# Whole-row modulation blocks, joint keys and values, row-block queries and a shuffled rotary in the front of an encoder layer

### What does this kernel compute?

```python
mod = jax.nn.silu(c) @ ada_w + ada_b
sh1, sc1, g1, sh2, sc2, g2 = jnp.split(mod[:, None, :], 6, axis=-1)
h = rms_norm(x, norm1_g) * (1 + sc1) + sh1
proj = h @ w_in
q = partial_rope(proj[..., OFF_AQ:OFF_AK].reshape(B, S, A_HEADS, A_HEAD_DIM), pos)
k = partial_rope(proj[..., OFF_AK:OFF_AV].reshape(B, S, A_KV_HEADS, A_HEAD_DIM), pos)
v = proj[..., OFF_AV:OFF_MQ].reshape(B, S, A_KV_HEADS, A_HEAD_DIM)
attn = windowed_gqa(q, k, v, attn_sink)
qk = jax.nn.silu(centred_dwconv(proj[..., OFF_MQ:OFF_MV], conv_w))
...
# partial_rope: of each head's 64 rows the first 16, as two halves x1, x2
rot = jnp.concatenate([x1 * cos - x2 * sin, x2 * cos + x1 * sin], axis=-1)
```

### What does the change do?

Block n of the modulation is now rows 256n to 256n+255 of both shift and scale (8 KB a row), so its four blocks add up in one PSUM bank, and the columns are turned once, scale first and then shift. Keys and values are one transfer. Queries are four pieces of 256 rows by 512 columns, and the four pairs of heads add up over the pieces in four banks; the split puts heads j and j+4 side by side. The order of loads is block 0, 1, 2, keys and values, block 3, two query pieces. The permutation product and ScalarE's copy are gone: VectorE reads the projection in PSUM, and its shuffle exchanges the halves. The low parts of the first two query pieces are made by GpSimd instead of VectorE. Rotations of the four query pairs stand together behind the fourth query piece.

```diff
             def load_first(n):
-                wide = first_blocks[n].rearrange("p (k i c) -> p k i c", k=KD, i=2)
-                for i in range(2):
-                    a = i * D + n * 2 * P
-                    sp.dma_start(wide[:, :, i, :], ada_w[0, :, a:a + 2 * P].rearrange("(k p) c -> p k c", p=P)
-                                 ).then_inc(first_landed[n], 16)
+                sp.dma_start(first_blocks[n].rearrange("p (k c) -> p k c", k=2),
+                             ada_w[0, 2 * n * P:(2 * n + 2) * P, 0:2 * D].rearrange("(k p) c -> p k c", p=P)
+                             ).then_inc(first_landed[n], 16)
+
+            def load_keys_values():
+                sp.dma_start(raw_ring[:, 0:2, :].rearrange("p s n -> p (s n)").rearrange("p (k c) -> p k c", k=KD),
+                             w_in[0, :, OFF_AK:OFF_AK + 2 * P].rearrange("(k p) c -> p k c", p=P)
+                             ).then_inc(landed[0], 16)
             load_first(0)
-            load_piece(("ak", 0))
             load_first(1)
-            load_piece(("av", 0))
+            load_first(2)
+            load_keys_values()
+            load_first(3)
             load_piece(("aq", 0))
-            load_first(2)
             load_piece(("aq", 1))
-            load_first(3)
+            def queries_out(piece):
+                j = piece[1]
+                wait_split(pe, piece)
+                w = split_piece(piece, 2)
+                for c in range(PAIRS):
+                    if j == 0:
+                        wait_bank(pe, f"raw{c + 1}")
+                    mm = split_product(bank(f"raw{c + 1}"), lambda a, k: w[a][:, k, c * P:(c + 1) * P],
+                                       lambda b, k: h_parts[b][:, 2 * j + k, :], 2, start=(j == 0), stop=(j == 3))
...
             def first_block(n):
...
-                w = first_blocks[n].rearrange("p (s g c) -> p s g c", s=4, g=4)
-                for s in range(4):
+                w = first_blocks[n].rearrange("p (k i g c) -> p k g i c", k=2, i=2, g=4)
+                for k in range(2):
                     for g in range(4):
-                        mm = pe.matmul(bank(name)[g * QUAD:(g + 1) * QUAD, 0:2 * P], cT[:, 2 * s + g // 2, :],
-                                       w[:, s, g, :], start=(s == 0), stop=(s == 3))
-                mm.then_inc(psum_full, 1)
+                        mm = pe.matmul(bank("first")[g * QUAD:(g + 1) * QUAD, :], cT[:, 2 * n + k, :], w[:, k, g, :, :],
+                                       start=(n == 0 and k == 0), stop=(n == 3 and k == 1))
+                if n == 3:
+                    mm.then_inc(psum_full, 1)
...
-            turn_tokens(0)
-            turn_tokens(1)
-            first_block(0)
...
+            for n in range(4):
+                turn_tokens(2 * n)
+                turn_tokens(2 * n + 1)
+                first_block(n)
+            turn_block(1)
             turn_block(0)
...
+            for k in range(KD):
+                columns_out(("ak", 0), range(k, k + 1))
+                columns_out(("av", 0), range(k, k + 1))
+            queries_out(("aq", 0))
+            queries_out(("aq", 1))
             def make_h(k):
-                act.wait_ge(scale1_ready, k // 2 + 1)
+                act.wait_ge(scale1_ready, 1)
+                wait_emptied(act, "column0")
             def rotate(n):
-                wait_emptied(dve, f"raw{n}")
+                wait_full(dve, f"raw{n}")
...
-                link(dve.tensor_tensor(two(rot[:, n, :]), two(raw[n % 2]), table("cos"), ALU.mult))
-                wait_full(dve, f"swap{n}")
-                link(dve.tensor_tensor(two(tmp[:, :]), two(bank(f"swap{n}")), table("sin"), ALU.mult))
-                emptied(dve.tensor_tensor(rot[:, n, :], rot[:, n, :], tmp[:, :], ALU.add))
-                wait_emptied(dve, f"swap{n}")
+                link(dve.tensor_tensor(two(rot[:, n, :]), two(bank(f"raw{n}")), table("cos"), ALU.mult))
+                half = ROPE_DIM // 2
+                lanes = list(range(half, ROPE_DIM)) + list(range(half)) + list(range(ROPE_DIM, 32))
+                emptied(dve.stream_shuffle(tmp[:, :], bank(f"raw{n}"), lanes))
+                wait_emptied(dve, f"raw{n}")
+                link(dve.tensor_tensor(two(tmp[:, :]), two(tmp[:, :]), table("sin"), ALU.mult))
+                dve.tensor_tensor(rot[:, n, :], rot[:, n, :], tmp[:, :], ALU.add).then_inc(rotated, 1)
+                dve.wait_ge(rotated, n + 1)
             for kind, what in STEPS:
-                if kind == "swap":
-                    rotate(what)
...
                 elif kind == "piece":
                     name, j = what
-                    if name == "mg":
+                    if (name, j) == ("aq", 3):
+                        for n in range(1, PAIRS + 1):
+                            rotate(n)
+                    elif name == "mg":
                         gates_apart()
```

More of the change, by code:

```diff
@@ L76 @@
 EARLY = {"ident": (0, 128), "maskL": (128, 256), "maskU": (256, 256), "cos": (512, 256),
-         "sin": (768, 256), "perm": (1024, 128), "pick": (1152, 2), "one": (1154, 1), "sum": (1155, 128)}
-EARLY_W = 1283
+         "sin": (768, 256), "pick": (1024, 2), "one": (1026, 1), "sum": (1027, 128)}
+EARLY_W = 1155
 LATE = {"tri": (0, 128), "ones": (128, 128), "iota": (256, 128), "iota4": (384, 4), "tokid": (388, 4),
@@ L130, in projection_steps @@
 def projection_steps():
-    steps, turn = [("swap", 0), ("values", None), ("swap", 1)], None
+    steps, turn = [("values", None)], None
     for name, j in PIECES[len(FIRST_PIECES):PIECES.index(("bg0", 0))]:
@@ L138, in projection_steps @@
             continue
[L139 to L142, removed]
+        if (name, j) == ("mq", 1):
             steps.append(("gates", None))
@@ L158, in finished_by @@
         return [(name, "v")] if j == KD - 1 else []
+    if name == "aq":
+        return [(f"raw{c + 1}", "v") for c in range(PAIRS)] if j == 3 else []
     if name in ("mv", "mo"):
@@ L168, in finished_by @@
         return [(f"bg{4 * int(name[2:]) + j}", "s")]
-    return [{"ak": ("raw0", "s"), "av": ("vT", "s"), "mg": ("gate_parts", "v"), "aq": (f"raw{j + 1}", "s")}[name]]
+    return [{"ak": ("raw0", "v"), "av": ("vT", "s"), "mg": ("gate_parts", "v")}[name]]
 SCORE_ORDER = (0, 2, 1, 3)
@@ L177, in list_groups @@
     turned = lambda *ks: [(f"xT{k}", "sv"[k % 2]) for k in ks]
[L178 to L181, removed]
+    g = [("cT", "s"), ("gainT", "v")] + turned(*range(KD)) + [("first", "v"), ("column1", "v"), ("column0", "v")]
     for piece in FIRST_PIECES:
@@ L184, in list_groups @@
     for kind, what in STEPS:
-        g += {"piece": lambda: finished_by(*what), "swap": lambda: [(f"swap{what}", "v")],
+        g += {"piece": lambda: finished_by(*what),
               "turn": lambda: [(f"turn{what}", "v")], "gateT": lambda: [("gateT", "s")],
@@ L214 @@
 BANK = {name: (n - 4) % BANKS for n, (name, _) in enumerate(GROUPS)}
-BANK.update({"cT": 2, "gainT": 3, "raw0": 0, "vT": 1, "raw1": 2, "raw2": 3})
+BANK.update({"cT": 2, "gainT": 3, "raw0": 0, "vT": 1})
 BANK.update({f"xT{k}": n for k, n in enumerate((0, 1, 2, 3, 4, 5, 4, 5))})
-BANK.update({f"first{n}": 6 for n in range(FIRST_BLOCKS)})
-BANK.update({f"column{n}": 7 for n in range(FIRST_BLOCKS)})
-PROJECTED = [name for name, _ in GROUPS[INDEX["raw2"] + 1:INDEX["score0.0"]]]
+BANK.update({"first": 6, "column0": 0, "column1": 7})
+PROJECTED = [name for name, _ in GROUPS[INDEX["vT"] + 1:INDEX["score0.0"]]]
 BANK.update({name: 7 - int(name[3:]) % 2 for name in PROJECTED if name.startswith("ada")})
-BANK.update({name: (n + 5) % 6 for n, name in enumerate(n for n in PROJECTED if not n.startswith("ada"))})
+BANK.update({name: (n + 1) % 6 for n, name in enumerate(n for n in PROJECTED if not n.startswith("ada"))})
 BANK.update({"turn4": 5, "gateT": 5, "mv0": 0, "mv1": 1, "mv2": 3, "mv3": 4,
@@ L328, in const @@
             return early[:, a:a + w]
-        ident, perm = const("ident"), const("perm")
+        ident = const("ident")
         rows = slot3[0:M_HEADS, 0:2048].rearrange("p (g t) -> p g t", g=4)
@@ L349, in hybrid_layer @@
         row_terms = g1b[:, :, :].rearrange("p r d -> p (r d)")[:, 0:5 * 256].rearrange("p (s n) -> p s n", s=5)
-        raw = [pTflat[:, n * 512:(n + 1) * 512] for n in range(2)]
         vT = pTflat[:, 1024:1536]
@@ L448, in hybrid_layer @@
         scale1_ready = sem("scale1_ready")
+        first_out = sem("first_out")
+        rotated = sem("rotated")
         h_made = sem("h_made")
@@ L526, in hybrid_layer @@
             at = slot_of(piece)
-            slot_count[at] = slot_count.get(at, 0) + 16 * (2 if piece[0] == "aq" else 1)
+            slot_count[at] = slot_count.get(at, 0) + (16 if piece != ("av", 0) else 0)
             piece_landed[piece] = slot_count[at]
+        piece_landed[("av", 0)] = 16
         first_blocks = [slots45[:, 0, :], slots45[:, 1, :], rot_pT[:, 0:4096], slot3[:, :]]
@@ L535, in raw_piece, with source_of, split_steps @@
```

(182 more changed lines are left out.)

### Where does the old version spend its time?

How to read it: one execution, slowest core, us unless ns; L and a number is a source line. 1 busy time by engine, 2 the same in 40 slices (tenths; PEclk the granted TensorE clock), 3 DMA queues, 4 the chain that set the end, 5 groups by cost and what they waited for, 6 DMA issues and landing times.

```text
span 775.8 us, 9948 instructions
## 1 busy us (share of the span) xinstructions
PE 709.9 (92%) x3694; PEld 564.7 (73%) x3694; DVE 518.1 (67%) x655; ACT 401.4 (52%) x488; POOL 172.3 (22%) x107
## 2 busy tenths in 40 slices
PE   3889999999999999999999899999999999999800
PEld 3567677777888788888888577888888888888600
DVE  2635653802545445887128799999999999999537
ACT  4432225223645636323225278777777777777323
POOL 0003233333223132359640100000011000000040
PEclk9999999999999999999998799999999999999965
DMA  9992677758415522575803599999999999994163
GB/s 314 298 284 75 183 235 241 244 161 233 123 28 207 146 82 70 202 221 201 325 0 123 187 419 378 374 405 389 393 410 393 395 405 388 388 392 168 74 230 122
DMA packets 79615, 192.22 MB, mean 248 GB/s; under 512 B 14350, under 2 KB 55574, under 8 KB 73436
## 3 DMA queue, kind: packets, MB, share of 16 engines
q1 hardware_dynamic: 72196, 169.86, 62.1%
q0 software_dynamic: 4272, 11.31, 4.0%
q10 hardware_dynamic: 3112, 10.59, 3.4%
HBM read 179.10 MB, written 16.83 MB: 253 GB/s over the span
## 4 chain that ended last, share of the span: by engine, by line
PE 67%; DVE 11%; issue 10%; ACT 5%; SPq 4%; DMA 2%; POOLq 0%; POOL 0%; DVEq 0%; ACTq 0%
PE psum L819 53%; PE psum L903 2%; ACT xbuf L1443 2%; SPq L671 2%; ACT xbuf L1451 2%; PE psum L1224 2%; PE psum L936 2%; SPq L638 2%; PE psum L1077 1%; DVE moe_low L2241 1%; PE psum L889 1%; DVE xbuf L1874 1%; DVE stat L1879 1%; DMA slot<-ada_w 1%; PE psum L1100 1%
## 5 line engine op out<-in xcount | busy, mean ns | idle before, releaser
L2354 POOL TENSOR_TENSOR low_ring<-front_ring,high_ring 128x1024 fp32r<-128x1024 f32 x49 | 119.4, 2440 | 262.1 <-ACT high_ring L1348 262.1
L1348 ACT ACTIVATE high_ring<-front_ring 128x1024 fp32r<-128x1024 f32 x51 | 53.9, 1056 | 172.7 <-PE psum L819 121.0
L2241 DVE TENSOR_TENSOR moe_low<-front_ring,half_high 128x2048 fp32r<-128x2048 f32 x48 | 109.3, 2290 | 12.5 <-ACT half_high L1532 12.2
L819 PE MATMUL psum<-h_low,high_ring 128*128 128x512 f32 x288 | 107.2, 390 | 0.0
L819 PE MATMUL psum<-half_high,xsT_low 128*128 128x512 f32 x256 | 102.1, 399 | 2.7 <-DVE moe_low L2241 1.4
L819 PE MATMUL psum<-half_high,xsT_high 128*128 128x512 f32 x256 | 100.3, 392 | 0.0
L819 PE MATMUL psum<-moe_low,xsT_high 128*128 128x512 f32 x256 | 100.2, 391 | 0.0
L1532 ACT ACTIVATE half_high<-front_ring 128x2048 fp32r<-128x2048 f32 x48 | 91.7, 1916 | 12.0 <-PE psum L819 9.8
L819 PE MATMUL psum<-h_high,low_ring 128*128 128x512 f32 x224 | 91.2, 407 | 1.2 <-DVE low_ring L1742 1.2
L819 PE MATMUL psum<-h_high,high_ring 128*128 128x512 f32 x224 | 87.4, 390 | 0.0
L2241 DVE TENSOR_TENSOR moe_low<-slots,half_high 128x2048 fp32r<-128x2048 f32 x32 | 73.1, 2287 | 1.0 <-ACT half_high L1532 0.9
(11 more groups left out here) (314 smaller groups left out, 1277.4 us busy)
## 6 DMA issues: line engine op xcount, KB each, us to landing
front_ring<-w_down SPq DMA_DIRECT2D x16, 2048.0 KB, 10.6
front_ring<-w_in SPq DMA_DIRECT2D x34, 512.0 KB, 6.1
xbuf<-ada_w SPq DMA_DIRECT2D x32, 512.0 KB, 4.4
slot<-w_gate SPq DMA_DIRECT2D x8, 2048.0 KB, 10.4
front_ring<-w_up SPq DMA_DIRECT2D x8, 2048.0 KB, 10.4
slots<-w_up SPq DMA_DIRECT2D x8, 2048.0 KB, 10.8
slots<-w_gate SPq DMA_DIRECT2D x8, 2048.0 KB, 10.2
y_rows<-inout ACTq DMA_DIRECT2D x16, 512.0 KB, 10.6
```

Of the source, the lines that this page charges most:

```text
L819: mm = pe.matmul(out, lhs(a, k), rhs(b, k), start=(start and k == 0 and a == 1), stop=(stop and k == count - 1 and (a, b) == (0, 0)))
L1348: act.activation(dst, src.rearrange("p (k n) -> p k n", k=KD), ACT.Copy).then_inc(high_ready, 1)
L2241: dve.tensor_tensor(low_of(slot, h), half_of(slot, h), half_high[place].bitcast(F32), ALU.subtract).then_inc(low_dve, 1)
L2354: pool.tensor_tensor(low, src, high.bitcast(F32), ALU.subtract).then_inc(low_ready, 1)
```

### What were the times without the change?

| what | before |
|---|---|
| time, median of 3 runs | 776.04 us (774.86 to 776.65) |
| span of the profiled execution | 775.8 us |
| its mean granted TensorE clock | 0.962 |
| PE busy | 709.9 us (92%) |
| DVE busy | 518.1 us (67%) |
| ACT busy | 401.4 us (52%) |
| POOL busy | 172.3 us (22%) |
| chain that ended last: PE, DVE, issue, ACT, SPq, DMA | 67%, 11%, 10%, 5%, 4%, 2% |

### What did the forecast say?

It took the front, to about 42 us, as bound by transfers and later stages by TensorE. Convolutions at 78.4 against 79.90 and the fifth rotary product gain 2.4 us, less 0.4 stall: 2.0 us, so 774.0 us, range 770.5 to 777.8.

### Did it help?

The kernel needs nearly the same time, 0.44% more.

The changed kernel takes 779.37 us (778.85 to 779.84, 4 runs), the kernel before beside it 775.99 us. The ratio is 1.0044, with a 95% interval of 1.003 to 1.0058: slower by about 3.4 us. The forecast was 774.0 us, faster by 2.

The account below looks back on a forecast made before the run.

Parts of the forecast that it names:

- the last modulation block would land about 9.5 us earlier: Front: 11.5 MB instead of 12.6 ahead of the block; 2.5 us start, 28.5 transfer, 1.5 latency, about 32.5 us.
- the first product with h would start at 39 us: Front: landing plus block (2 to 3.34 us), copies, transposes, scaling and first h, an estimated 6.5 us, so 39.
- idle time would cost 1.2 us of clock: Front: TensorE's idle time before the first h lowers its clock, costing about 1.2 us, so 77.2 becomes 78.4.
- the forecast 78.4: End of the front's products: 34.0 us of attention products and 4.2 of others after 39, plus clock, against 79.90.
- the old convolutions begin at 79.90 us: Baseline from the profile: convolution products of the kernel before start at 79.90 us, after TensorE restarts at 42.11.
- the rotary products are worth 0.86 us each: TensorE: removed rotary products save 0.86 us each, four before 79.90 us and one behind.
- VectorE's 15 us of rotations might stall TensorE: Ahead of gates and convolutions: four rotations at once make 15 us of VectorE backlog; 0.4 us of stall taken.
- the danger named as the strongest way to the other side: Convolution stage: backlog delays ScalarE's SiLU and the next weight split, TensorE stalls by 4 us: 778.0 us.
- The sizes taken for the parts, 1.27 and 1.11 us: VectorE: each rotation about 1.27 + 0.69 + 1.11 us and a shuffle guessed at 0.7.
- what the front gains reaches the end: Later stages: bound by TensorE, so 2.0 us of gain should reach the end.

### Why was the prediction wrong?

The forecast was a gain of 2.0 us; the measured outcome is a loss of 3.4 us (ratio 1.0044, 1.003 to 1.0058). Two costs made it. The main one, which the forecast left out wholly, is a wait of 2.57 us at 188 us, 100 us behind the front: PSUM banks are numbered by a group's place in a list, the change takes ten groups out of it, and the first attention scores moved into the bank of the last output-gate tile, which ScalarE empties last. With the old bank numbers put back, the changed kernel's ratio fell to 1.0017 (1.0008 to 1.0027); with only the numbers moved, the kernel before rose to 1.0049 (1.0029 to 1.0069): by these ratios the banks cost 2.1 and 3.8 us. The second cost was seen and sized too small: TensorE's low clock in the front. With idle matmuls holding the clock the ratio was 1.0000 (0.9986 to 1.0013), and 0.9975 (0.9964 to 0.9986) with the old banks too. So with both mended the change is faster by 0.25%, 1.9 us. That this is close to the 2.0 us forecast is chance: the forecast counted a loss for the clock, had no idle matmuls, and set out from a long execution of the kernel before.

Point by point:

- That the last modulation block would land about 9.5 us earlier, near 32.5 us, held: its products started at 32.95 us against 42.11. The rows of 8 KB came mostly at 400 to 440 GB/s, where 410 was assumed. The Trainium skill asks for large descriptors where transfers bind ("Perfetto Trace Analysis", What "DMA-bound" means); the trace agrees, with about 345 GB/s for the narrow slices before. Two small slips do not matter: 11.5 MB at 410 GB/s are 28.0 us and not 28.5, and TensorE's last product before its old wait starts at 38.4 us but ends at 38.8.
- That the first product with h would start at 39 us, 6.5 us behind the landing, missed by 1.6 us: it started at 40.57. The block took 3.63 us at the low clock, 1.97 at the full one, and copies, transposes, scaling, the first h and its split took the other 4 us. With the clock held the start was 38.93 us.
- That idle time would cost 1.2 us of clock was the mis-sized term. The first 96 products took 25.16 us in the profiled execution and 23.85 in another, 22.36 with the clock held: 1.5 to 2.8 us, besides 1.7 us in the block. The old order has products to run between its blocks. It showed a low clock only in the last block, and not always: 3.34 us in one execution, 1.93 in another.
- So the convolutions began at 81.07 us, and at 79.86 in a second execution, and not at the forecast 78.4. With the clock held they began at 76.62.
- That the old convolutions begin at 79.90 us was read from one execution, and a long one: in another trace with the old front they began at 78.33. Against that the forecast start of 78.4 is no gain at all. So about 1.6 us of the forecast gain came from the execution that it was measured against.
- That the rotary products are worth 0.86 us each held: five products of that size put back cost 4.3 us in the chain. They hid that the regrouped front alone is a loss: with the old banks and those products the ratio was 1.0087 (1.007 to 1.0104).
- That VectorE's 15 us of rotations might stall TensorE, and the danger named as the strongest way to the other side, a stall of 4 us in the convolutions, did not come: the rotations took 12.8 us, and the convolution stage ran without a gap. The sizes taken for the parts, 1.27 and 1.11 us, were means of operations of 0.69 us and of longer ones that ran beside GpSimd; here one operation of the four rotations was long, at 1.66 us.
- That what the front gains reaches the end, since later stages are bound by TensorE, is the step that failed worst. The later stages had changed too, in a place that the diff does not show. The Trainium skill has the rule ("Perfetto Trace Analysis", Matmuls): independent groups should rotate through different banks, so that the emptying of one overlaps the next group's products. The trace agrees, with 2.57 us where the next group came back to a bank still being emptied, and no wait where it had been empty for long.

What stays open: the second block of scores starts its softmax about 0.37 us later behind the first in the changed kernel, with the old bank numbers too; and the idle matmuls were not tried in the kernel before, so how much it would gain by them is not known. The first appears on VectorE, ahead of its first reading of those scores.

### What carries over to other kernels?

Where buffers or banks are numbered by a place in a list, a change that adds or removes entries moves all that follows: compare the owner of each bank before and after, and look for the first group whose bank is emptied last. Work that fills the gaps of a transfer-bound front has two values, its own time and the clock that it keeps; when it is moved behind the last transfer, count the block and the first products at half the clock, or fill the gap with idle matmuls.

### What did the runs show of the hardware?

- Behind idle stretches of 5.34 and 2.72 us on TensorE the granted clock of the changed kernel was 0.54 from 41 to 47 us in one execution and 0.76 in another, with TensorE busy throughout. The same 96 products took 25.16 and 23.83 us.
- A wait of 2.57 us on TensorE also lowered the clock in some executions and not in others: from 187 to 192 us it was 0.66, 0.70 and 0.86 in three traces and 1.00 in one. The same 16 score records took 3.4 us in the three and 2.0 in the one. So one wait cost 2.6 us or about 3.6.
- With the old front the last modulation block ran at the full clock in one execution (1.93 us, TensorE idle for 1.56 us ahead of it) and mostly at the low one in another (3.34 us, idle for 3.32 us). No edit of the front made this difference of 1.4 us.
- VectorE's shuffle of 128x512 f32 out of PSUM took 0.742 us, little more than a multiplication of that shape (0.692 us). The rotary operations of 128x512 with both operands in SBUF took 0.69 us, or up to 1.67 us in the changed kernel and 2.45 in the kernel before. Every long one ran while GpSimd formed a low part of a weight split (the one of 1.67 us at 57.00 us, GpSimd busy from 55.12 to 61.07), and all that ran with GpSimd idle took 0.69. Those that read PSUM stayed at 0.69 us beside GpSimd too. So moving low parts to GpSimd can lengthen VectorE's work in SBUF.
